# Second tile's layer norm in quarters of the row, and later places for some transposes

## The diff under test

Of the second token tile (t = 1) of the first nine layer norms, x is written in four quarters of 256 features and not in two halves. VectorE turns between writing a quarter and making the low part of an earlier one. TensorE transposes the quarters at four places of the next stage's first products, ScalarE copies each of them (`tail_scalar`), and the products wait by quarters. They lie in PSUM banks 4 to 7. The second half of the first tile (t = 0) is transposed behind the stage's last products and not ahead of them, and its low part is made behind the second tile's last residual. The tenth layer norm stays in halves.

```diff
@@ -458,35 +458,49 @@
 
         HC = KC // 2
 
+        def ln_chunks(n, t):
+
+            return HC // 2 if t == 1 and 0 <= n < N_LN - 1 else HC
+
+        def ln_written(n, t, h):
+
+            return 6 * n + 2 * t + h + 1
+
         def turned(n, t, h):
 
-            return 4 * (n + 1) + 2 * t + h + 1
+            return 2 * t + h + 1 if n < 0 else 2 * TT + ln_written(n, t, h)
 
         def turn_bank(n, t, h):
-            return 6 + h if n >= 0 else 4 + 2 * t + h
+            if n < 0:
+                return 4 + 2 * t + h
+            return (4 if t else 6) + h
 
         def turn_view(n, t, h):
-            return ps[:, turn_bank(n, t, h), :].rearrange("p (c s) -> p c s", s=P)
-
-        def half_x(tile, t, h):
-            return tile[:, h * HC:(h + 1) * HC, t * P:(t + 1) * P]
+            k = ln_chunks(n, t)
+            return ps[:, turn_bank(n, t, h), 0:k * P].rearrange("p (c s) -> p c s", s=P)
+
+        def piece_x(tile, n, t, h):
+            k = ln_chunks(n, t)
+            return tile[:, h * k:(h + 1) * k, t * P:(t + 1) * P]
 
         def ln_turn(pe, n, t, h):
             if n >= 0:
-                pe.wait_ge(ln_x, 4 * n + 2 * t + h + 1)
-            for c in range(HC):
-                k = h * HC + c
+                pe.wait_ge(ln_x, ln_written(n, t, h))
+            for c in range(ln_chunks(n, t)):
+                k = h * ln_chunks(n, t) + c
                 m = T(ps[:, turn_bank(n, t, h), c * P:(c + 1) * P], x[:, t, k * P:(k + 1) * P])
             m.then_inc(ln_t, 1)
 
         def ln_high(act, n, t, h):
             act.wait_ge(ln_t, turned(n, t, h))
-            nc.scalar.activation(half_x(xthi, t, h), turn_view(n, t, h), ACT.Copy).then_inc(x_hi, 1)
+            nc.scalar.activation(piece_x(xthi, n, t, h), turn_view(n, t, h),
+                                 ACT.Copy).then_inc(x_hi, 1)
 
         def ln_low(dve, n, t, h):
             dve.wait_ge(x_hi, turned(n, t, h))
-            nc.vector.tensor_tensor(half_x(xtlo, t, h), turn_view(n, t, h),
-                                    half_x(xthi, t, h).bitcast(F32), ALU.subtract).then_inc(x_lo, 1)
+            nc.vector.tensor_tensor(piece_x(xtlo, n, t, h), turn_view(n, t, h),
+                                    piece_x(xthi, n, t, h).bitcast(F32),
+                                    ALU.subtract).then_inc(x_lo, 1)
 
         def wait_x(pe, n, t, h):
             pe.wait_ge(x_lo, turned(n, t, h))
@@ -502,7 +516,7 @@
                 in1=ps[:, 2 * t + j, :], op0=ALU.mult, op1=ALU.add))
             link.mark(nc.vector.bn_stats(stats[:, 2 * t + j, :], res[:, t, half]))
 
-        def ln_normal(dve, link, n, t):
+        def ln_root(dve, link, n, t):
 
             dve.wait_ge(link.s, link.n)
             link(nc.vector.bn_aggr(mv[:, t, :], stats[:, 2 * t:2 * t + 2, :].rearrange(
@@ -519,20 +533,22 @@
                                                     op1=ALU.mult))
                 link(nc.vector.scalar_tensor_tensor(out=y, in0=k, scalar=1.5, in1=y,
                                                     op0=ALU.add, op1=ALU.mult))
-            if t == 0:
+
+        def ln_write(dve, link, n, t, h):
+            w = ln_chunks(n, t) * P
+            part = slice(h * w, (h + 1) * w)
+            if t + h == 0:
                 dve.wait_ge(gb_loaded, 32 * (n + 1))
-            for h in range(2):
-                half = slice(h * 512, h * 512 + 512)
-                link(nc.vector.scalar_tensor_tensor(
-                    out=res[:, t, half], in0=res[:, t, half], scalar=mv[:, t, 0:1],
-                    in1=gb[:, 0, half], op0=ALU.subtract, op1=ALU.mult))
-                nc.vector.scalar_tensor_tensor(
-                    out=x[:, t, half], in0=res[:, t, half], scalar=y, in1=gb[:, 1, half],
-                    op0=ALU.mult, op1=ALU.add).then_inc(ln_x, 1)
+            link(nc.vector.scalar_tensor_tensor(
+                out=res[:, t, part], in0=res[:, t, part], scalar=mv[:, t, 0:1],
+                in1=gb[:, 0, part], op0=ALU.subtract, op1=ALU.mult))
+            nc.vector.scalar_tensor_tensor(
+                out=x[:, t, part], in0=res[:, t, part], scalar=rs[:, t:t + 1], in1=gb[:, 1, part],
+                op0=ALU.mult, op1=ALU.add).then_inc(ln_x, 1)
 
         def ln_gpsimd(pool, n):
 
-            pool.wait_ge(ln_x, 4 * (n + 1))
+            pool.wait_ge(ln_x, 6 * (n + 1))
             load_gb(pool, n + 1)
 
         def load_gb(pool, n):
@@ -563,34 +579,47 @@
                         ready(k)
                     if t + j == 2 and k == end and n < N_LN - 1:
                         ln_turn(pe, n, 0, 0)
-                        ln_turn(pe, n, 0, 1)
                     tiles, chunk0 = src(k)
                     m = acc_piece(u, t, j, tiles, chunk0, opens and k == 0, k == end)
                     if t + j == 2:
                         m.then_inc(w_done[u.slot], 1)
                     elif k == end:
                         m.then_inc(acc_bank, 1)
+            if n < N_LN - 1:
+                ln_turn(pe, n, 0, 1)
 
         def tail_vector(dve, link, n, split, last_unit, upto):
 
             split.to(upto)
             ln_residual(dve, link, n, 0, 0, last_unit)
             ln_residual(dve, link, n, 0, 1, last_unit)
-            ln_normal(dve, link, n, 0)
+            ln_root(dve, link, n, 0)
+            ln_write(dve, link, n, 0, 0)
+            ln_write(dve, link, n, 0, 1)
             ln_residual(dve, link, n, 1, 0, last_unit)
             if n < N_LN - 1:
                 ln_low(dve, n, 0, 0)
-                ln_low(dve, n, 0, 1)
             ln_residual(dve, link, n, 1, 1, last_unit)
-            ln_normal(dve, link, n, 1)
-            if n < N_LN - 1:
-                ln_low(dve, n, 1, 0)
-                ln_low(dve, n, 1, 1)
+            if n == N_LN - 1:
+                ln_root(dve, link, n, 1)
+                ln_write(dve, link, n, 1, 0)
+                ln_write(dve, link, n, 1, 1)
+                return
+            ln_low(dve, n, 0, 1)
+            ln_root(dve, link, n, 1)
+            ln_write(dve, link, n, 1, 0)
+            ln_write(dve, link, n, 1, 1)
+            ln_low(dve, n, 1, 0)
+            ln_write(dve, link, n, 1, 2)
+            ln_low(dve, n, 1, 1)
+            ln_write(dve, link, n, 1, 3)
+            ln_low(dve, n, 1, 2)
+            ln_low(dve, n, 1, 3)
 
         def tail_scalar(act, n, split, upto):
             split.to(upto)
             for t in range(TT if n < N_LN - 1 else 0):
-                for h in range(2):
+                for h in range(KC // ln_chunks(n, t)):
                     ln_high(act, n, t, h)
 
         HEAD_OF = {}
@@ -608,10 +637,12 @@
             wait_split(pe, head[1])
             for t in range(TT):
                 for c in range(KC):
-                    if c % HC == 0:
-                        wait_x(pe, n, t, c // HC)
+                    if c % ln_chunks(n, t) == 0:
+                        wait_x(pe, n, t, c // ln_chunks(n, t))
                     if (t, c) == (0, KC - 1):
                         ln_turn(pe, n, 1, 0)
+                    if t == 1 and c in (2, 4):
+                        ln_turn(pe, n, 1, 1 + c // 2)
                     if (t, c) == (1, KC - 1):
                         for i, u in enumerate(head):
                             at = slots.index(u.slot) * S
@@ -1299,8 +1330,8 @@
                                     j == 0, j == 3)
 
             for t in range(TT):
-                wait_x(pe, 1, t, 0)
                 for j in range(2):
+                    wait_x(pe, 1, t, j * t)
                     wait_split(pe, q[j])
                     project(q[j], j, 0, t, 0)
                     if t == 0 and j == 1:
@@ -1308,6 +1339,7 @@
                     m = project(q[j], j, 0, t, 1)
                     if t == 1:
                         m.then_inc(w_done[q[j].slot], 1)
+                        ln_turn(pe, 1, 1, 2 + j)
                 if t == 0:
                     ln_turn(pe, 1, 1, 1)
             pe.wait_ge(mem_loaded, 16)
@@ -1315,7 +1347,7 @@
             for j in range(2, 4):
                 wait_split(pe, q[j])
                 for t in range(TT):
-                    wait_x(pe, 1, t, 1)
+                    wait_x(pe, 1, t, j if t else 1)
                     for n in range(2):
                         m = project(q[j], j, 0, t, n)
                 m.then_inc(w_done[q[j].slot], 1)
@@ -1910,19 +1942,20 @@
                                  stop=True, skip_group_check=True).then_inc(L["l_num"], 1)
 
             for t in range(TT):
-                wait_x(pe, 7, t, 0)
                 for j in range(2):
+                    wait_x(pe, 7, t, j * t)
                     wait_split(pe, VG[j])
                     m = token_pieces(VG[j], j, t)
                     if t == 1:
                         m.then_inc(w_done[VG[j].slot], 1)
+                        ln_turn(pe, 7, 1, 2 + j)
                 if t == 0:
                     ln_turn(pe, 7, 1, 0)
                     ln_turn(pe, 7, 1, 1)
             for j in range(2, 4):
```

(4 more changed lines are left out.)

## What the kernel has to compute

```python
for i in range(DEPTH):          # first block: attention mixers and a squared-ReLU MLP
    ...
    x = _layernorm(DEEPNORM_ALPHA * x + m, ln_mix_g[i], ln_mix_b[i])
    x = _layernorm(DEEPNORM_ALPHA * x + _sqrelu_mlp(x, ffn_w_up[i], ffn_w_down[i]),
                   ln_ffn_g[i], ln_ffn_b[i])
...
for l in range(DEPTH):          # second block: SwiGLU, conv or mLSTM mixer, SwiGLU
    x = layer_norm(alpha * x + 0.5 * swiglu(x, ffn_w_gate[l, 0], ffn_w_up[l, 0], ffn_w_down[l, 0]),
                   ln_g[l, 0], ln_b[l, 0])
    ...
    x = layer_norm(alpha * x + mix, ln_g[l, 1], ln_b[l, 1])
    x = layer_norm(alpha * x + 0.5 * swiglu(x, ffn_w_gate[l, 1], ffn_w_up[l, 1], ffn_w_down[l, 1]),
                   ln_g[l, 2], ln_b[l, 2])
```

## Baseline

| what | value |
|---|---|
| time, median of 3 runs | 1593.34 us |
| the profiled execution, its own time | 1595.48 us |
| span of the profiled execution | 1593.7 us |
| TensorE (PE) busy | 1557.3 us, 98% |
| VectorE (DVE) busy | 1077.0 us, 68% |
| ScalarE (ACT) busy | 752.9 us, 47% |
| mean granted clock of TensorE | 0.997 |
| chain that ended last, by engine | PE 81%, DVE 12%, ACT 3%, issue 1%, DMA 1% |

### One profiled run, no edit

One profiled execution on the slowest core, in us unless ns is written; L12 is line 12 of the kernel. 1 busy time (PEld: TensorE's weight loads), 2 busy tenths in 40 slices (PEclk: granted clock), 3 DMA queues, 4 the chain that ended last, 5 costly groups with the idle time before them and its releaser, 6 DMA issues.

```text
span 1593.7 us, 20708 instructions
## 1 busy us (share of the span) xinstructions
PE 1557.3 (98%) x8570; PEld 1338.0 (84%) x8570; DVE 1077.0 (68%) x1390; ACT 752.9 (47%) x874; POOL 18.5 (1%) x77
## 2 busy tenths in 40 slices
PE   7999999999999999999999999999999999999997
PEld 6878888799888888888888888887888888788886
DVE  6777656868766567655777665577555868965557
ACT  4734444357254353544455254444444365444542
POOL 1000000000000000000000000000000000000000
PEclk9999999999999999999999999999999999999999
DMA  8446655553465565666474655546555562475551
GB/s 265 133 142 210 199 190 185 191 178 108 151 219 186 193 198 189 187 194 198 143 230 133 205 186 190 185 159 224 194 190 185 157 210 94 132 237 185 185 189 49
DMA packets 198444, 285.97 MB, mean 179 GB/s; under 512 B 9287, under 2 KB 167055, under 8 KB 198351
## 3 DMA queue, kind: packets, MB, share of 16 engines
q1 hardware_dynamic: 194943, 272.20, 52.6%
q0 software_dynamic: 3264, 11.93, 2.3%
q10 hardware_dynamic: 144, 0.52, 0.1%
HBM read 283.58 MB, written 1.05 MB: 179 GB/s over the span
## 4 chain that ended last, share of the span: by engine, by line
PE 81%; DVE 12%; ACT 3%; issue 1%; DMA 1%; SPq 0%; DVEq 0%; ACTq 0%
PE ps L397 39%; PE ps L426 25%; PE ps L430 13%; DVE wlo L293 2%; PE ps L449 2%; ACT whi L288 2%; DVE x L529 1%; DVE res L526 1%; DVE stats L503 1%; DVE res L500 1%; DVE xt L488 1%; DVE nt L518 1%; DMA raw<-in_mla_w_dq 1%; DMA raw<-in_w_in_mlstm 1%; PE ps L1577 1%
## 5 line engine op out<-in xcount | busy, mean ns | idle before, releaser
L293 DVE TENSOR_TENSOR wlo<-raw,whi 128x2048 fp32r<-128x2048 f32 (+2 forms) x259 | 576.7, 2256 | 232.6 <-ACT whi L288 231.4
L288 ACT ACTIVATE whi<-raw 128x2048 fp32r<-128x2048 f32 (+2 forms) x262 | 483.0, 1879 | 20.3 <-DMA raw<-in_w_in_mlstm 4.8
L397 PE MATMUL ps<-whi,yt 128*128 128x512 f32 (+1 forms) x1472 | 462.4, 387 | 1.7 <-DVE wlo L293 1.0
L426 PE MATMUL ps<-xt,whi 128*128 128x512 f32 x1728 | 431.8, 392 | 0.0
L426 PEld LDWEIGHTS ps<-xt,whi 128*128 128x128 f32 x1728 | 314.7, 189 | 58.2
L397 PEld LDWEIGHTS ps<-whi,yt 128*128 128x128 f32 x1472 | 275.5, 189 | 56.8 <-DVE wlo L293 2.3
L397 PE MATMUL ps<-wlo,yt 128*128 128x512 f32 (+1 forms) x736 | 284.4, 386 | 0.0
L430 PEld LDWEIGHTS ps<-xt,wlo 128*128 128x128 f32 x1728 | 235.8, 191 | 16.8
L430 PE MATMUL ps<-xt,wlo 128*128 128x256 f32 x1728 | 241.1, 283 | 0.0
L397 PE MATMUL ps<-whi,xt 128*128 128x512 f32 (+4 forms) x778 | 221.5, 363 | 3.6 <-DVE wlo L293 2.7
L721 ACT ACTIVATE arena<-ps 128x512 f32<-128x512 f32 x108 | 64.1, 594 | 285.1 <-PE ps L430 285.1
(11 more groups left out here) (229 smaller groups left out, 923.1 us busy)
## 6 DMA issues: line engine op xcount, KB each, us to landing
raw<-in_ffn_w_up SPq DMA_DIRECT2D x76, 1024.0 KB, 5.4
raw<-in_ffn_w_down SPq DMA_DIRECT2D x76, 1024.0 KB, 4.9
raw<-in_ffn_w_gate SPq DMA_DIRECT2D x44, 1024.0 KB, 5.3
raw<-in_diff_w_qkv SPq DMA_DIRECT2D x12, 1024.0 KB, 5.2
raw<-in_w_in_conv SPq DMA_DIRECT2D x10, 1024.0 KB, 5.3
raw<-in_w_out SPq DMA_DIRECT2D x8, 1024.0 KB, 4.9
raw<-in_w_in_mlstm SPq DMA_DIRECT2D x7, 1024.0 KB, 7.6
raw<-in_w_in_mlstm SPq DMA_DIRECT2D x8, 768.0 KB, 4.2
```

What stands on the lines that cost most here:

```text
L288: nc.scalar.activation(whi[:, u.slot, 0:u.size], raw[:, u.slot, 0:u.size], ACT.Copy).then_inc(w_hi[u.slot], 1)
L293: nc.vector.tensor_tensor(wlo[:, u.slot, 0:u.size], raw[:, u.slot, 0:u.size], whi[:, u.slot, 0:u.size].bitcast(F32), ALU.subtract).then_in ...
L397: m = nc.tensor.matmul(out_, p, q, start=first and n == 0, stop=last and n == 2, skip_group_check=True)
L426: nc.tensor.matmul(o.rearrange("p (a n) -> p a n", a=2), parts[c][0], xt2[:, :, c, :], start=c == 0, stop=False, skip_group_check=True)
```

## On the chip

Run time went up by 1.9%.

The changed kernel takes 1624.42 us, the median of 5 runs (1620.70 to 1626.06), against 1593.34 us: a ratio of 1.0192, 95% interval 1.0180 to 1.0204. It is 31 us slower. The span of its profiled execution is 1622.4 us, 28.7 us more than before; of the kernel before, the profiled execution (1595.48 us) was 2.1 us above its median, so that the traces differ by less than the medians.

What follows compares the result with a forecast made beforehand. The prediction took TensorE to bound the kernel, with the hand-over chain through VectorE's layer norm. Losses of 15 us in seven hand-overs, about 3.5 and about 2 us in two others were summed to 20 us; forecast 1612 us, range 1603 to 1620.

Steps and rivals of the forecast that it cites:

- main mechanism: Hand-overs between stages: ScalarE's last copy waits for the fourth quarter's transposes, so the third unit's low part ends near 1096.9.
- a net loss of 2.1 us in each of seven hand-overs: TensorE reaches the third unit's low part near 1094.3, waits about 2.6 us; net some 2.1 us lost each, 15 us.
- the hand-overs into the differential attention and the mLSTM mixer: Differential attention: ScalarE's three splits start some 5 us later, costing about 3.5 us; mLSTM mixer: about 2 us, partly covered by loads.
- the sum of 20 us: All nine hand-overs: 15 us over seven, about 3.5 us into differential attention, about 2 us into the mLSTM mixer.
- What the change was to win: TensorE's waits for freshly written x, 7.4 us in 14 waits over the whole span: nearly all the direct win possible.
- The way to the other side: Third unit's split has more slack or another order; 0.9 us won at nine hand-overs, near 1586 us; chance of faster 0.07.

## Review

### Why the prediction was wrong

- **Direction and main mechanism were right.** A hand-over is a layer norm with the next stage's first products; there are nine. The prediction said that ScalarE's order is kept while its last copy of the hand-over now waits for transposes deep in the next stage's products, and that the split of the next stage's third weight unit (the high part on ScalarE, then the low part on VectorE), which stands behind that copy, comes too late for TensorE. That is the main cause of the measured 31 us. With ScalarE's high part of that unit put ahead of the second tile's copies, and all the rest of the change kept, the kernel took 1598.24 us in place of 1624.42 us: 26 of the 31 us were gone. And in the kernel before, with its halves untouched, extra copies that made the same split late cost 25 us (1617.83 us).
- **The waits were sized nearly right.** In the hand-over n = 6 the prediction had TensorE at the third unit at 1094.3 and the low part's end at 1096.9 us; counted from the stage's start, the trace has 1094.3 and 1096.6. It expected a wait of about 2.6 us and a net loss of 2.1 us in each of seven hand-overs; the trace has waits of 2.37 to 2.40 us, and a net loss of 1.9 to 2.0 us in the two of them where nothing else came on top. For the hand-overs into the differential attention and the mLSTM mixer it expected 3.5 and about 2 us. They lost 5.11 and 3.11 us, with a dip of the clock in each; with 1.5 us taken off for a dip that leaves 3.6 and 1.6 us. These terms together were to be 20 us, and by the same reckoning measured about 19 us (the stages of the nine hand-overs grew by 29.4 us in the traces; seven times 1.5 us are taken off). The forecast of 1612 us is 1.3 us less than this sum gives on top of 1593.34 us, and no reason was stated.
- **The step that failed is a term that was left out: TensorE's clock.** The sum priced a wait at its own length. Behind seven of the nine new waits the granted clock fell to 0.50 for some 3.4 us, so that the matmuls behind the wait ran at half speed. Stages with such a dip lost 3.36 to 3.60 us, against 1.93 and 1.99 us without it: 1.5 us for each dip in the mean, some 10.5 us for the seven. With this term the sum of 20 us would have been 30 to 31 us. The rows of before that the sum rested on showed no such dip in a hand-over, and the waits there were 1.1 us at most. Apart from its idle end, the kernel before has one fall of the clock, in the first stage, at a wait of 1.47 us, and the sum had no term drawn from it.
- **What the change was to win was small, as it said.** Waits for a freshly written x fell from 7.4 to 2.0 us. The first tile's later transposes, alone in the kernel before, made no difference (ratio 0.9996, 95% interval 0.9986 to 1.0005): 2.3 us of waits for x went and 2.0 us of waits for the first tile's low part came.
- **The way to the other side did not come about.** It needed more slack in the third unit's split. There was almost none: the smallest delay tried, a copy of 512 elements a partition ahead of the split in the kernel before, already made TensorE wait 0.27 us.

### What to carry to other kernels

When a piece of work is cut finer so that its last part finishes later, look at what stands behind that last part in the program of each engine that takes part: an engine with half of its time idle still runs in order, and work of the next stage queued there is held up. Put such work ahead of the pieces, in the idle time that they leave, and on every engine of the chain: with ScalarE's part of it alone moved, waits of 2.25 and 2.82 us stayed in two of the nine hand-overs, where VectorE's part still stood behind its last piece. Moving that too was not tried.

An idle gap of TensorE is not always worth its own length. In a kernel that keeps it at the full clock, look in the trace for the granted clock behind the longest gaps, and give a new gap of a few microseconds a second term for the half-speed stretch behind it. Here a dip cost 1.5 us on top of a wait of 2.4 us, and stood behind five of seven such waits.

### What the hardware showed that was not expected

The clock's dips are of one length and not certain. In these traces each one lasted 3.4 us, with 1.7 us missing from the full clock, whether the wait was 2.4 or 3.8 us. Of 14 waits of 2.37 to 2.60 us ahead of the next stage's third weight unit, 8 came with a dip: 5 of 7 in the changed kernel and 3 of 7 in the kernel before with two extra copies in each hand-over. Of the seven waits of 0.27 to 1.60 us in the kernel before with one extra copy none did. A wait of 2.25 us came with none and one of 2.82 us with one, in the changed kernel with the high part put ahead.

Short waits are not safe for all that. In the first stage all six traces have one and the same wait of 1.47 us. In three of them (the kernel before, the changed kernel with the high part put ahead, and the kernel before with one extra copy) a dip begins within 0.9 us of its end, and in three it does not. The kernel before, with the PEclk third from the end:

```profile
82.53 0.90 PE L449 MATMUL ps<-ident,arena 128*128 128x128 f32 x3 [1.47 <-DVE arena L926]
83.00:84.00 1.00, 1.00 (x5) 0.74 (x4) 0.51 (x3) 0.91 (x3) 0.00 (x0) 0.50 0.00 0
```

The changed kernel at the same place:

```profile
83.16 0.55 PE L449 MATMUL ps<-ident,arena 128*128 128x128 f32 x3 [1.47 <-DVE arena L957]
83.00:84.00 1.00, 0.72 (x4) 0.48 (x5) 0.10 (x1) 1.00 (x5) 0.00 (x0) 1.00 0.00 0
```

And in the kernel before with one extra copy a dip stood behind two waits of 0.96 and 0.79 us close together, at a hand-over that got no extra copy; the kernel before has waits of 0.99 and 0.80 us there, and no dip. This dip cost nothing in the end, since TensorE had a later wait of 0.96 us in that stage which the delay took up: the stage is 0.08 us shorter than in the kernel before. What decides among waits of the same length was not tried, and stays open.
